# Two of four token tiles of an expert layer computed densely from streamed tables instead of gathered rows

## What was changed

Tile 0 is gathered as before. Tiles 1 and 2 are computed densely: all 128 x 128 experts are streamed, 128 at a time, in 128 steps. In a step, the first layer multiplies a chunk of `dense_u` (a new, transposed copy of the u table) with the 256 tokens, gelu is taken of all, the result is multiplied by a gate matrix that is zero where a token hasn't picked an expert, and the second layer multiplies with a chunk of v, for both tiles. Both layers use the split form. The gate matrix is built during tile 0, four tokens at a time, as a product of one-hot rows and columns (`hot_rows` on VectorE, `hot_columns` on GpSimd, `dense_gates` on TensorE, `take_gates` on ScalarE), written to memory and read back by batches of 8 steps. Tile 3 is gathered, one gather in each step; its sum over v is done on VectorE (`value_sum`) instead of TensorE. The row buffers become 8 and then 6. The top-k pieces are reordered and 13 of the 17 are placed beside tile 0's 64 pairs, three beside the steps.

```diff
-UV = 10
+UV = 6
+DENSE = (1, 2)
+LAST_GATHERED = 3
...
+        PIECE_N = [0, 0, 4, 1, 5, 2, 6, 7, 3, 8, 9, 10, 11, 12, 13, 14, 15]
...
+        HOT_AT = {}
+        for _q in range(DN // 4):
+            HOT_AT.setdefault(31 + _q * 20 // 32 if _q < 32 else 52 + (_q - 32) * 12 // 32, []).append(_q)
...
+            def dense_chunk(c):                                     # SyncE
+                kind, n = DENSE_ORDER[c]
+                if c >= 8:
+                    sp.wait_ge(chunk_done, CHUNKS + c - 7)
+                rows_ = dense_u[n] if kind == "u" else experts[n * P:(n + 1) * P, D:2 * D]
+                sp.dma_start(d_raw[c % 8], rows_.rearrange("p (k m) -> p k m", m=P)).then_inc(dense_landed(c)[0], 16)
...
+            for g in range(DN // GROUP):
+                sp.wait_ge(s["gate_taken"], 4 * g + 4)
+                if g:
+                    sp.wait_ge(gate_out, 16 * g)
+                sp.dma_start(gate_rows.ap()[g], staged[g % 2]).then_inc(gate_out, 16)
+            sp.wait_ge(gate_out, 16 * (DN // GROUP))
...
+            def first_layer(n):                                     # TensorE
+                c = CHUNK_OF["u", n]
...
+                for k in range(DT):
+                    last = three(ps[:, H_BANK[n], 0:DN], [d_high[c % 4][:, k, :], d_low[c % 8][:, k, :]],
+                                 [x[:, k, D0:D0 + DN] for x in (hi2, parts(3))], k == 0, k == DT - 1)
+                last.then_inc(chunk_done, 1)
+
+            def second_layer(n):
+                c = CHUNK_OF["v", n]
+                pe.wait_ge(s["a_low"], n + 1)
+                pe.wait_ge(v_low_dve, VLOW1 - VLOW0 + n + 1)
...
+                for u, t in enumerate(DENSE):
+                    for half in range(2):
+                        last = three(ps[:, Y_BANK[t] + half, :], [a_parts[n % 3][:, 2 * i + u, :] for i in range(2)],
+                                     [x[:, half * 512:half * 512 + 512] for x in v2], False, n == STEPS_D - 1)
...
+            for n in range(STEPS_D + 2):
+                if n < STEPS_D:
+                    first_layer(n)
...
+                if n >= 2:
+                    second_layer(n - 2)
...
+            for n in range(STEPS_D):                                # ScalarE
+                act.wait_ge(chunk_done, CHUNKS + CHUNK_OF["u", n] + 1)
...
+                fn(gelu_out[n % 2], ps[:, H_BANK[n], 0:DN], ACT.Gelu).then_inc(s["d_gelu"], 1)
+                if n + 2 < STEPS_D:
+                    dense_upper("u", n + 2)
+                act.wait_ge(s["a_set"], n + 1)
...
+                fn(a_parts[n % 3][:, 0:2, :], a_full[n % 2].rearrange("p (a b) -> p a b", b=P), ACT.Copy).then_inc(s["a_hi"], 1)
...
+                act.wait_ge(s["dots"], PHASE1 + n + 1)
+                fn(hgel[:, g:g + 1], hdot[:, g:g + 1], ACT.Gelu).then_inc(s["gelu"], 1)
...
+                fn(coef[:, g:g + 1], gates[:, LAST_GATHERED, n:n + 1], ACT.Copy, scale=hgel[:, g:g + 1]).then_inc(s["coef"], 1)
+                dense_upper("v", n)
...
+            for n in range(STEPS_D + 1):                            # VectorE
...
+                    dve.wait_ge(s["d_gelu"], n + 1)
+                    v.tensor_tensor(a_full[n % 2].rearrange("p (g t) -> p g t", t=GROUP),
+                                    gelu_out[n % 2].rearrange("p (g t) -> p g t", t=GROUP),
+                                    gate_in_sb[b % 2][:, :, r * GROUP:(r + 1) * GROUP], ALU.mult).then_inc(s["a_set"], 1)
+                    dot(PAIRS + n, LAST_GATHERED).then_inc(s["dots"], 1)
+                    dve.wait_ge(s["a_hi"], n + 1)
+                    v.tensor_tensor(a_parts[n % 3][:, 2:4, :], a_full[n % 2].rearrange("p (a b) -> p a b", b=P),
+                                    a_parts[n % 3][:, 0:2, :].bitcast(F32), ALU.subtract).then_inc(s["a_low"], 1)
+                if n:
+                    value_sum(n - 1)
+                if n < STEPS_D:
+                    c = CHUNK_OF["v", n]
+                    dve.wait_ge(hi_ready, CHUNKS + c + 1)
+                    v.tensor_tensor(d_low[c % 8], d_raw[c % 8], d_high[c % 4].bitcast(F32), ALU.subtract).then_inc(v_low_dve, 1)
+                for p, step in TOP_IN.get(n, ()):
+                    best(p, step)
...
+            for n in range(STEPS_D):                                # GpSimd
+                if n + 2 < STEPS_D:
+                    dense_low(n + 2)
+                if n + 4 < STEPS_D:
+                    gather(PAIRS + n + 4)
```

`value_sum` and the parts of `hot_rows`, `hot_columns` and `dense_low` that do the work are these:

```diff
+                v.scalar_tensor_tensor(total, rows_[:, D:2 * D], coef[:, at:at + 1], so_far, ALU.mult, ALU.add).then_inc(s["v_summed"], 1)
...
+                for i in range(4):
+                    last = v.tensor_scalar(a[:, i, :], iota, rows_[:, i:i + 1], gate_of[:, i:i + 1], ALU.is_equal, ALU.mult)
...
+                for i in range(4):
+                    last = g_.tensor_scalar(b[:, i, :], iota, cols[:, i:i + 1], None, ALU.is_equal)
...
+                g_.tensor_tensor(d_low[c % 8], d_raw[c % 8], d_high[c % 4].bitcast(F32), ALU.subtract).then_inc(w_ready, 1)
```

More of the change, by code:

```diff
@@ L61 @@
 PAIRS = PH * TOPK
-UV = 10
+UV = 6
+DIAGS = 10
 ROWS = 8
+DENSE = (1, 2)
+LAST_GATHERED = 3
+D0 = P * DENSE[0]
+DN = P * len(DENSE)
+GROUP = 16
+BATCH = 8
 PARTS = 4
@@ L414, in build @@
         UV0 = len(first_rows)
-        assert CONST["iota16"][0] >= level_at + 2 * D
+        assert CONST["iota"][0] >= level_at + 2 * D and len(rows_of) == UV
+        flat_n = n_all[:, :, :].rearrange("p k t -> p (k t)")[:, 0:DT * SEQ].rearrange("p (k t) -> p k t", t=SEQ)
+        squares = flat_n[:, :, 0:P]
+        choice = [flat_n[:, 3 * u:3 * u + 3, D0 + DN:SEQ] for u in range(len(DENSE))]
+        rstd_row = diag[:, DIAGS - 2:DIAGS, :].rearrange("p a b -> p (a b)")
+        zero_row = rstd_row[0:1, 0:P]
@@ L435, in build @@
-        GATE_AT = {pair: _p for (pair, _), _steps in TOP_AT.items() for _p, _i in _steps if _i == 8}
+        for _p, _first in ((1, 0), (2, 4), (3, 8), (4, 12), (5, 17), (6, 21), (7, 25), (8, 30), (9, 34), (10, 38), (11, 42), (12, 46),
+                           (13, 55)):
+            for _i, (_pair, _slot) in enumerate(SLOTS):
+                TOP_AT.setdefault((_first + _pair, _slot), []).append((_p, _i))
+        GATE_AT = {pair: _p for (pair, _), _steps in TOP_AT.items() for _p, _i in _steps if _i == 8}
@@ L476, in build @@
         VLOW1 = VLOW0 + 8
[L477 to L480, removed]
+        outb = diag[:, 0:DT, :].rearrange("p a b -> p (a b)")
+        out_of = [outb, total, uv[:, 1, 0:D], uv[:, 0, 0:D]]
+        hdot = sb("hdot", [P, UV0])
+        hgel = sb("hgel", [P, UV0])
+        coef = sb("coef", [P, UV0])
         gsum = sb("gsum", [P, 2])
@@ L505, in _, with gates_back @@
                 sp.dma_start(home(n)[0], weights[n].rearrange("p (k m) -> p k m", m=P)).then_inc(home(n)[2], 16)
[L506 to L510, removed]
+            def dense_chunk(c):
[4 more added lines that the diff above has]
+                sp.dma_start(d_raw[c % 8], rows_.rearrange("p (k m) -> p k m", m=P)).then_inc(dense_landed(c)[0], 16)
+            def gates_back(b):
+                if b:
+                    sp.wait_ge(gate_back, 16 * b)
+                sp.dma_start(gate_in_sb[b % 2], gate_rows.ap()[:, :, BATCH * b:BATCH * b + BATCH, :].rearrange("g p i t -> p g (i t)")
+                             ).then_inc(gate_back, 16)
+            sp.wait_ge(chunk_done, CHUNKS)
+            for c in range(4):
+                dense_chunk(c)
+            for g in range(DN // GROUP):
[4 more added lines that the diff above has]
+            sp.wait_ge(gate_out, 16 * (DN // GROUP))
+            for c in range(4, 8):
+                dense_chunk(c)
+            gates_back(0)
+            for c in range(8, len(DENSE_ORDER)):
+                dense_chunk(c)
+                kind, n = DENSE_ORDER[c]
+                b = (n + 2) // BATCH
+                if kind == "u" and (n + 2) % BATCH == 0 and 1 <= b < NKEYS // BATCH:
+                    if b >= 2:
+                        sp.wait_ge(s["a_set"], BATCH * (b - 1))
+                    gates_back(b)
+            for f, t in enumerate(FINISH[:-1]):
+                sp.wait_ge(s["y_out"], f + 1)
+                sp.dma_start(out[t * P:(t + 1) * P, :], out_of[f]).then_inc(s["stored"], 16)
+            t = FINISH[-1]
             for half in range(2):
@@ L1200, in by_tokens, with row_sums @@
                 last.then_inc(s["tok_mm"], 1)
-            def residual(t):
-                for half in range(2):
[L1205 to L1214, removed]
+            def row_sums(src):
+                for k in (0, DT - 1):
+                    last = mm(ps[:, 5, 0:DN], ones, src[:, k, D0:D0 + DN], start=k == 0, stop=k > 0)
+                last.then_inc(s["tok_sum"], 1)
@@ new lines, in residual, with turn_choice @@
+            def residual(t, bank, blocks_=range(3), start=False, stop=False):
+                for half in range(2):
+                    for j in blocks_:
```

(154 more changed lines are left out.)

324 lines of the change are left out of this document (212 added, 112 removed).

## What the kernel has to compute

```python
def _peer(x, w_pq, sub_keys, expert_u, expert_v):
    q = (xf @ w_pq).reshape(n_tok, P_HEADS, 2, P_DHALF)
    s = jnp.einsum('thpd,phkd->thpk', q, sub_keys)
    top_s, top_i = lax.top_k(s, P_TOPK)
    ...
    best_s, pos = lax.top_k(cand_s, P_TOPK)
    idx = jnp.take_along_axis(cand_i, pos, axis=-1)
    gate = jax.nn.softmax(best_s.astype(jnp.float32), axis=-1).astype(x.dtype)
    ...
    def block(args):                       # 128 tokens at a time
        xt, it, gt = args
        u = expert_u[it]
        h = jax.nn.gelu(jnp.einsum('td,tkd->tk', xt, u), approximate=False)
        v = expert_v[it]
        return jnp.einsum('tk,tkd->td', gt * h, v)
...
x = x + _peer(h2, w_pq[l], sub_keys[l], expert_u[l], expert_v[l])
return _rmsnorm(x, final_norm)
```

## The kernel as it stood

| | |
|---|---|
| median of 3 runs | 2927.56 us |
| span of the profiled execution | 2925.8 us |
| that execution's own time | not listed apart from the three runs (2928.57, 2923.22, 2927.56 us) |
| PE / DVE / ACT / POOL busy | 88% / 57% / 38% / 35% |
| gathered by the software queue | 536.9 MB of 684.47 MB |
| chain that ended last | PE 55%, DMA 26%, DVE 9%, ACT 4%, issue 4% |

### One profiled run, no edit

The page is one execution under the profiler, slowest core; times in us unless marked ns, Lnnn a source line. Parts: engine busy times, 40 slices in busy tenths (PEclk is TensorE's granted clock), DMA queues, the critical chain, the costliest instruction groups (busy, mean ns, idle before and its releaser), DMA issues.

```text
span 2925.8 us, 30701 instructions
## 1 busy us (share of the span) xinstructions
PE 2586.1 (88%) x10794; PEld 1719.7 (59%) x10794; DVE 1664.4 (57%) x3119; ACT 1104.5 (38%) x2544; POOL 1025.4 (35%) x718
## 2 busy tenths in 40 slices
PE   7999999998998999999999999777777777777777
PEld 6776688886778888898788555333333333333322
DVE  3165444414687342478436766776666666666644
ACT  3255422223676443436533333333222322232222
POOL 3221344442000034432344444444434444444432
PEclk9999999999999999999999999999999999999999
DMA  4111233333421123312234999999999999999997
GB/s 151 53 37 50 72 94 95 99 102 106 164 80 37 37 72 94 100 52 87 72 94 168 417 407 418 420 421 422 421 421 422 421 420 419 420 412 422 416 422 320
DMA packets 119702, 684.47 MB, mean 234 GB/s; under 512 B 16448, under 2 KB 17920, under 8 KB 53136
## 3 DMA queue, kind: packets, MB, share of 16 engines
q0 software_dynamic: 73728, 536.90, 44.2%
q1 hardware_dynamic: 32720, 116.93, 12.5%
q10 hardware_dynamic: 13120, 28.89, 2.8%
HBM read 674.20 MB, written 8.47 MB: 233 GB/s over the span
## 4 chain that ended last, share of the span: by engine, by line
PE 55%; DMA 26%; DVE 9%; ACT 4%; issue 4%; POOL 1%; ACTq 0%; PEldq 0%; DVEq 0%; PEld 0%; POOLq 0%
DMA arena<-in_experts,arena 26%; PE ps L550 12%; PE ps L552 12%; PE ps L551 12%; PE ps L1280 5%; PE ps L1258 4%; DVE arena L2602 3%; PE ps L704 1%; PE ps L944 1%; ACT coef L1949 1%; PE ps L974 1%; PE ps L733 1%; PE ps L958 1%; PE ps L1106 1%; POOL arena L2690 1%
## 5 line engine op out<-in xcount | busy, mean ns | idle before, releaser
L1280 PE MATMUL ps<-arena 128*128 128x512 f32 x1384 | 658.3, 620 | 179.1 <-ACT arena L1953 179.0
L2626 POOL TENSOR_TENSOR ring_r<-ring,w_hi 128x1024 fp32r<-128x1024 f32 x171 | 416.7, 2437 | 1038.2 <-ACT w_hi L1304 921.5
L2690 POOL DMA_INDIRECT arena<-in_experts,arena x437 | 468.4, 1072 | 601.8 <-PE ps L1280 454.2
L2602 DVE SCALAR_TENSOR_TENSOR arena<-arena,ring 128x1024 f32<-128x1024 f32 x346 | 421.2, 1226 | 314.6 <-DMA arena<-in_experts,arena 313.6
L1280 PEld LDWEIGHTS ps<-arena 128*128 128x128 f32 x1384 | 260.5, 196 | 564.7 <-ACT arena L1953 285.9
L550 PE MATMUL ps<-hi_r,w_hi 128*128 128x512 f32 x1120 | 452.5, 404 | 18.5 <-DVE low_r L2111 6.8
L552 PE MATMUL ps<-hi_r,ring_r 128*128 128x512 f32 x1088 | 426.1, 392 | 0.0
L1943 ACT ACTIVATE hgel<-hdot 128x2 f32<-128x2 f32 (+1 forms) x257 | 52.1, 203 | 794.8 <-DVE arena L2602 769.2
L551 PE MATMUL ps<-slot_r,w_hi 128*128 128x512 f32 x896 | 349.5, 390 | 0.0
L1304 ACT ACTIVATE w_hi<-ring 128x1024 fp32r<-128x1024 f32 x171 | 180.7, 1057 | 430.8 <-PE ps L552 424.3
L550 PEld LDWEIGHTS ps<-hi_r,w_hi 128*128 128x128 f32 x1120 | 211.8, 189 | 77.6 <-issue 27.0
(11 more groups left out here) (392 smaller groups left out, 4138.2 us busy)
## 6 DMA issues: line engine op xcount, KB each, us to landing
ring<-in_weights SPq DMA_DIRECT2D x211, 512.0 KB, 3.5
arena<-in_experts,arena POOLq DMA_INDIRECT x437, 17.7
h_rest<-h_all ACTq DMA_DIRECT2D x2, 2048.0 KB, 8.1
arena<-decay_rows ACTq DMA_DIRECT2D x2, 2048.0 KB, 12.1
arena<-low_rest ACTq DMA_DIRECT2D x2, 2048.0 KB, 10.3
h_all<-in_xT ACTq DMA_DIRECT2D x2, 1056.0 KB, 6.2
h_all<-in_xT ACTq DMA_DIRECT2D x1, 2048.0 KB, 7.7
low_rest<-slot_r ACTq DMA_DIRECT2D x1, 2048.0 KB, 7.4
```

The lines of the kernel that those rows point to most:

```text
L1280: last = mm(ps[:, yb + half, :], diag[:, at, :], rows_[:, D + half * 512:D + half * 512 + 512], start=e % PAIRS == 0, stop=e == TT * PAIRS ...
L2602: last = v.scalar_tensor_tensor(rows_[:, 0:D], rows_[:, 0:D], 1.0, h2tok[t], ALU.mult, ALU.mult, accum_out=hdot[:, at:at + 1])
L2626: g_.tensor_tensor(low, raw, w_hi[:, n % PAIR].bitcast(F32), ALU.subtract).then_inc(w_ready, 1)
L2690: g_.indirect_dma_start(rows, None, experts, bass.IndirectOffsetOnAxis(ap=idxu[:, t, col:col + 1], axis=0)).then_inc(landed, 16)
```

## A guess before measuring

The prediction took tile 0 as bound by VectorE and the 128 steps mainly by DMA, with some handovers. It summed 1615 + 450 + 20 + 781 and 20 us for finishes to 2886 us, predicting 2885 us, between 2775 and 2990.

## On the chip

The edit cost 3.1% of the run time.

The changed kernel takes 3017.09 us (median of 4 runs, 3009.8 to 3019.18), the one before 2925.84 us in the same session: ratio 1.0308, 95% interval 1.029 to 1.0326. It is slower, by 91 us, and outside the range that was given (2775 to 2990).

What follows compares the result with a forecast made beforehand.

Steps and rivals of the forecast that it cites:

- The step as the largest of five sums: Second stage, 128 steps: slowest engine's sum, DMA at 5.4 to 6.3 us, plus some handovers gives 6.1 us, 781 us in all.
- The single terms of the step: Per step: TensorE 5.5 us, VectorE 4.7, ScalarE two of 1.06 and small ones, GpSimd 2.44 + 1.07, DMA 5.4 to 6.3.
- Tile 0 at 450 us, bound by VectorE: First stage: top-k pieces and dots 180 + 157 us, selections 50, preparation 20, some waits; gathers 325 us, TensorE below.
- the forecast's terms without waits: VectorE in tile 0: 12.5 top-k pieces 180 us, 128 dots 157 us, 256 selections 50 us, preparation 20 us.
- The turn and the end: Between the stages the last gate rows go out and come back, about 20 us; three finishes at the end, 20 us.
- The named way to the other side: Steps: only four gathers ahead, sharing queues with tables at 310 GB/s, VectorE waits; 7.0 us a step, 3000 us; slower 0.34.

## Looking back

### Why the prediction was wrong

The forecast was 2885 us, and the kernel took 3017.09 us against 2925.84 us before. The main cause: in each of the 128 steps GpSimd's subtraction of 2.5 us, which reads SBUF, holds up VectorE's instructions with two SBUF inputs, so that the step takes 6.69 us instead of the 6.1 us reckoned. With that one subtraction moved to VectorE, which has less idle time in the steps than any other engine (busy for 195 of 200 us), the kernel took 2921.01 us. The second cause is the last 12 pairs of tile 0, 139 us long, where GpSimd's work and TensorE's gate products had been given no time.

**The step as the largest of five sums.** The forecast added up each engine's instructions by itself, GpSimd 3.5 us, ScalarE 3.3 us, VectorE 4.7 us, TensorE 5.5 us, transfers 5.4 to 6.3 us, took the largest and added little for handovers. This is the step that failed: VectorE and GpSimd don't run side by side here. The dot took 3.42 us beside the subtraction, 1.22 us without it; when the subtraction was made to wait for the dot, the dot took 1.21 us and the next two-input instruction 3.41 us, and the kernel's time was the same (3014.18 us). VectorE's 4.7 us and 2.1 us of standing in an instruction are 6.8 us, about the measured step. That VectorE looked busy for 195 of 200 us hid it: the waiting stands inside the duration, and no wait is shown.

The rows that the forecast was worked out from could not tell it, since in the kernel before no arithmetic of GpSimd runs beside the dots. But the trace of that kernel shows it in an earlier stage. VectorE's subtraction L2404, also 128x1024 with two SBUF inputs, takes 1.21 us five times and 3.36 to 3.42 us three times, and those three run beside a product of GpSimd (L2678) that reads SBUF (start us, us, what, and in brackets the idle time before):

```profile
1327.89 1.21 DVE L2404 TENSOR_TENSOR ring_r<-ring,w_hi 128x1024 fp32r<-128x1024 f32 x1
1350.70 3.42 DVE L2404 TENSOR_TENSOR ring_r<-ring,w_hi 128x1024 fp32r<-128x1024 f32 x1
1349.37 3.67 POOL L2678 TENSOR_TENSOR h_all<-arena 128x1024 f32<-128x1024 f32 x1 [4.27 <-ACT arena L1842]
```

The Trainium skill states it: "SBUF — State Buffer", section "Who interferes with whom", says that a VectorE instruction with two SBUF inputs contends with a GpSimd instruction that reads SBUF, "not with one that only writes it", and the page's "Summary: rules for kernel authors" that in this pairing the second to issue is blocked until the first is done. The runs agree, nearly to the full length: a dot that started 0.22 us after such a subtraction ended 1.08 us after its end, and alone a dot takes 1.22 us. With GpSimd only writing zeros for as long as before (three fills of 0.955 us, which leaves the low part of u out of the products) the dots took 1.22 us and the kernel 2886.49 us. That this is the forecast's figure is chance: the steps were 0.46 us shorter than forecast, tile 0 and the turn longer.

In tile 0 it is GpSimd that waits. Its one-hot selections, which read SBUF too, take 0.59 us, and up to 2.5 us where they meet the dots, while tile 0's dots stay at 1.20 to 1.38 us (durations in ns, min/median/max, then the first and the last start):

```profile
L2996 POOL TENSOR_SCALAR arena<-con,n_all x168: 590/596/2539, 1818.1 to 2121.3; 128x128 f32<-128x128 f32 x168
```

**The single terms of the step.** They held, but for GpSimd's. With zeros written instead of the subtraction, the step was 5.64 us with TensorE busy for 198 of 200 us; 5.5 us had been reckoned. VectorE was then busy for 170 of 200 us, which is 4.8 us a step. The transfers ran at 389 GB/s with a share of 1.01, so a step's transfers need no more than 5.64 us, near the lower end of the 5.4 to 6.3 us given. GpSimd, busy for 117 of 200 us in the changed kernel, needed 3.9 instead of 3.5 us, as its gathers took longer to issue.

**Tile 0 at 450 us, bound by VectorE.** It took 505 us. VectorE's sum was nearly right: it was busy for 431 us, against the 407 us that the forecast's terms without waits come to (its one-hot selections took 79 us, not the 50 estimated). The first 52 of 64 pairs took 365 us with VectorE busy for 348. The last 12 pairs took 139 us with VectorE busy for 83: the forecast had left out of this stage GpSimd's one-hot selections and TensorE's gate products. There GpSimd's two gathers and about eleven selections of 0.59 us or more make 9 us a pair, and a ring came on top: with six row buffers a gather waits for TensorE's newest pair, the columns that the selections make stand behind the gather in GpSimd's queue, and TensorE's next gate product waits for the columns. TensorE, having stood for 3.7 us, then ran these products at a granted clock of 0.50 (1.2 GHz), 2.05 us for eight. With the columns put ahead of the gathers these pairs took 112 us and the kernel 2990.05 us; with the late columns on VectorE 101 us and 2976.65 us.

**The turn and the end.** To the turn between tile 0 and the steps, where the last gates go out to memory and come back, 20 us were given, and it took 32 us; the end took 18 us, with 20 given. With the first gates read back ahead of the tables the kernel took 3016.5 us, as good as the same: the wait for them fell from 14.7 to 11.5 us only, as TensorE's residual products end nearly as late.

**The named way to the other side.** The forecast's strongest reason for a slower kernel was 3000 us by steps of 7.0 us, since late gathers would hold up VectorE. The size is near, by luck, and the mechanism is another: in 200 us of steps VectorE waited for no transfer at all, and with the reading of GpSimd away the same transfers went on at 389 instead of 326 GB/s.

Together: steps 69 us (850 against 781), tile 0 55 us, turn 12 us, less 5 us at the start and the end: 131 us, the whole of 3017 - 2886.

The idea behind the change is sound. With the subtraction and the late columns on VectorE, and the first gate batch read before the tables, the kernel took 2870.59 us, ratio 0.9796 (0.9776 to 0.9815) to the kernel before.

### What to carry to other kernels

Where a stage is priced as the largest of several engines' sums, add GpSimd's arithmetic on SBUF to VectorE's two-input instructions before taking the largest: here 2.5 us on GpSimd cost more than the same work in 1.22 us on a VectorE that seemed full. Here an instruction whose duration had two values for one shape (1.21 and 3.42 us) was standing behind another engine inside its duration. Ask a trace for the shortest and the longest of a line as well as its mean; the trace of the kernel before had such a pair already. When a queue holds both issues that wait for the newest result and work that others wait for, put the work first, and count the ring again when the number of buffers goes down.

### What was not expected of the hardware

- A blocked VectorE instruction shows no wait: it starts, and its duration grows by what is left of GpSimd's instruction (from 1.22 to 3.42 us beside one of 2.56 us). GpSimd's subtraction, which starts first here, wasn't stretched much: 2.52 us against 2.44 us in earlier stages. Where VectorE is first, GpSimd's instruction grows instead: one-hot selections of 0.59 us took up to 2.5 us in tile 0.
- Moving the subtraction changed which instruction stood and not the cost: 6.69 us a step with the dot blocked, 6.67 us with the value sum blocked.
- GpSimd's issue of a gather took longer: 1.07 us before, 1.36 us on average after, about 1.68 us in the steps with the subtraction on VectorE. The traces show with what: in the changed kernel, from 2160 to 2990 us, 119 of 122 issues start while a two-input instruction of VectorE runs and end 0.82 to 0.84 us after it does, and the three others take 0.95 us. So an issue stands behind such an instruction as well. No run varied it.
